# Rotary halves exchanged by copies, keys projected once, and the low-rank gate in four column groups

## What was changed

The rotation by matmul goes: ScalarE copies the four 32-partition quarters of the bank crosswise into a second tile, then the whole bank, and VectorE does its three passes from there; the sign has moved into the table of sines. The two attention key heads are projected in one job instead of two doubled ones; VectorE writes the second arrangement (heads exchanged) with two half-tile additions. The gate projection of 16 columns takes 16 float32 matmuls on unsplit weights, four column groups in turn; the four partial sums are added in the gate's second matmul, whose weights stand four times in SBUF, and the row of ones is set at the start of the stage instead of at the head of the mixing stage. The cut diff, in the order definitions, job list, TensorE, ScalarE, VectorE:

```diff
--- before.py
+++ after.py
-    freq = np.stack([10000.0 ** (-(p % 32) * 2 / 64), 1 / 10000.0 ** ((p % 32) / 31), np.zeros(P) + (p >= 31)], 1)
+    sign = np.where(p % 64 < 32, -1, 1)
+    freq = np.stack([sign * 10000.0 ** (-(p % 32) * 2 / 64), sign / 10000.0 ** ((p % 32) / 31), np.zeros(P) + (p >= 31)], 1)
...
-        GWB = [SMALL[0:17, 32 + 128 * l:160 + 128 * l] for l in range(LAYERS)]
+        GWB = [SMALL[:, 32 + 128 * l:160 + 128 * l] for l in range(LAYERS)]
...
+        HALVES = [STAT[:, i, :] for i in range(4)]
...
+        def quarters(w, c0, m, dst, reads, **more):
+
+            return job("G", [[cols(w, c0, m)]], None, dst, m=m, reads=reads, **more)
...
+        def turned_halves(jobs, cos, sin):
+
+            return followed([dict(j, how="halves") for j in jobs],
+                            lambda j: dict(kind="N", chunks=[], of=j, cos=cos, sin=sin, by="dve", how="turn"))
...
-            jobs = with_rope([feat(w, 128 * i, src, z(AQ + i)) for i in range(4)]
-                             + [twice(w, 512 + 64 * g, src, z(AK + g)) for g in range(2)],
-                             ROT64, ROPE[:, 0, :], ROPE[:, 1, :])
-            jobs += with_rope([feat(w, 1280 + 128 * i, src, z(RQ + i)) for i in range(4)],
-                              ROT64, ROPE[:, 2, :], ROPE[:, 3, :])
+            jobs = turned_halves([feat(w, 128 * i, src, z(AQ + i)) for i in range(4)]
+                                 + [feat(w, 512, src, z(AK), swapped=z(AK + 1))], ROPE[:, 0, :], ROPE[:, 1, :])
+            jobs += turned_halves([feat(w, 1280 + 128 * i, src, z(RQ + i)) for i in range(4)],
+                                  ROPE[:, 2, :], ROPE[:, 3, :])
...
-            jobs += [feat(w, 3072, src, Z[0:16, GAT, :], m=16)]
+            jobs += [quarters(w, 3072, 16, z(GAT), [x[:, k, :].bitcast(F32) for x in (HI, LO) for k in range(KD)],
+                              how="gates", l=l)]
...
-                                    k=[half(AK + t // 2, h, k0 * B, n) for h in range(2)], bias=WINDOW[:, 2 * B - n:2 * B],
+                                    k=[half(AK + (t // 2 + h) % 2, h, k0 * B, n) for h in range(2)], bias=WINDOW[:, 2 * B - n:2 * B],
...
-                    load(GWB[l][0:16, :], io["gla_gate_w"][l])
+                    for a in range(4):
+                        load(GWB[l][32 * a:32 * a + 16, :], io["gla_gate_w"][l])
...
+                    elif j["kind"] == "G":
+                        w, nk = slot(j["chunks"][0])
+                        if s == "odd_in":
+                            pe.wait_ge(x_shifted, 2 * KD)
+                        n = len(j["reads"])
+                        for k0 in range(0, n, 4):
+                            for q in range(4):
+                                ins = mm(bank[32 * q:32 * q + m, :], w[:, (k0 + q) % nk, 0:m], j["reads"][k0 + q],
+                                         start=(k0 == 0), stop=(k0 == n - 4))
...
                 def gate_logits():
-                    pe.wait_ge(gla_to_pe, me.after(gla_to_pe))
...
-                        ins = mm(bank[:, tt * B:tt * B + B], Z[0:17, GAT, tt * B:tt * B + B], GWB[l], start=True, stop=True)
+                        ins = mm(bank[:, tt * B:tt * B + B], Z[:, GAT, tt * B:tt * B + B], GWB[l], start=True, stop=True)
...
+                    elif how == "halves":
+                        if n_halves[0] >= 4:
+                            act.wait_ge(halves_used, n_halves[0] - 3)
+                        to = HALVES[n_halves[0] % 4]
+                        n_halves[0] += 1
+                        for q in range(4):
+                            other = 32 * (q ^ 1)
+                            fn(to[32 * q:32 * q + 32, :], bank[other:other + 32, :], ACT.Copy).then_inc(me.signals(act_step), 1)
+                        fn(j["dst"], bank, ACT.Copy).then_inc(me.signals(acc_free_act), 1)
+                    elif how == "gates":
+                        act.wait_ge(gates_open, j["l"] + 1)
+                        for q in range(4):
+                            r = slice(32 * q, 32 * q + m)
+                            fn(j["dst"][r, :], bank[r, :], ACT.Copy).then_inc(me.signals(act_step if q < 3 else acc_free_act), 1)
...
+            def turned_by_halves(j):
+                d, to = j["of"]["dst"], HALVES[n_halves[0] % 4]
+                n_halves[0] += 1
+                dve.wait_ge(acc_free_act, j["of"]["evicted"])
+                dve.wait_ge(*me.last)
+                tt(to, to, j["sin"], ALU.mult).then_inc(me.signals(dve_step), 1)
+                tt(d, d, j["cos"], ALU.mult).then_inc(me.signals(dve_step), 1)
+                dve.wait_ge(*me.last)
+                if "swapped" in j["of"]:
+                    for a in range(2):
+                        r, o = slice(64 * a, 64 * a + 64), slice(64 - 64 * a, 128 - 64 * a)
+                        tt(j["of"]["swapped"][o, :], d[r, :], to[r, :], ALU.add).then_inc(me.signals(dve_step), 1)
+                    dve.wait_ge(*me.last)
+                tt(d, d, to, ALU.add).then_inc(me.signals(halves_used), 1)
...
-                def gate_input():
-                    nc.vector.tensor_copy(GTMP[0:16, :], z(GAT)[0:16, :]).then_inc(me.signals(dve_step), 1)
-                    dve.wait_ge(*me.last)
-                    nc.vector.memset(z(GAT)[0:32, :], 1.0).then_inc(me.signals(dve_step), 1)
-                    dve.wait_ge(*me.last)
-                    nc.vector.tensor_copy(z(GAT)[0:16, :], GTMP[0:16, :]).then_inc(me.signals(gla_to_pe), 1)
...
-                gate_input()
...
+                    nc.vector.memset(SMALL[:, 32:288], 0.0).then_inc(me.signals(dve_step), 1)
...
                     if s == "proj":
+                        nc.vector.memset(z(GAT), 1.0).then_inc(me.signals(gates_open), 1)
```

More of the change, by code:

```diff
@@ L315, in build @@
         sq_ready, sq_used, rstd_ready, normed = sem("sq_ready"), sem("sq_used"), sem("rstd_ready"), sem("normed")
+        halves_used, gates_open, x_shifted = sem("halves_used"), sem("gates_open"), sem("x_shifted")
         gla_to_act, gla_to_pe, gla_act = sem("gla_to_act"), sem("gla_to_pe"), sem("gla_act")
@@ L740, in split_chunks @@
                         c += 1
-                    n_jobs += j["kind"] != "M"
+                    n_jobs += j["kind"] not in ("M", "N")
             return got
@@ L764, in _ @@
             pool.wait_ge(pe_met, 1)
+            pool.wait_ge(dve_met, 1)
             with nc.allow_non_contiguous_dma(reason="small operands, a feature to a partition"):
@@ L911, in linear @@
                 for j in jobs:
+                    if j["kind"] == "N":
+                        continue
                     bank = begin(j["by"])
@@ L1375, in shifted_late @@
                 act.wait_ge(lo_ready, lows + k + 1)
-                fn(X[:, k, :], X[:, k, :], ACT.Identity, bias=LNB[:, n, k:k + 1], scale=1.0).then_inc(me.signals(act_step), 1)
+                fn(X[:, k, :], X[:, k, :], ACT.Identity, bias=LNB[:, n, k:k + 1], scale=1.0).then_inc(me.signals(x_shifted), 1)
             def inputs(tiles, added=False, first=0):
@@ L1407, in gelu @@
                 fn(GELUED[:, n % 2, :], CONVED[:, n % 2, :], ACT.Gelu_apprx_tanh).then_inc(me.signals(gelu_ready), 1)
-            n_gelu = [0]
+            n_gelu, n_halves = [0], [0]
             def linear(jobs, l, tail=None, late=None, hold=False):
@@ L1799, in rope @@
                 tt(d, d, RT, ALU.add).then_inc(me.signals(dve_step), 1)
+            def turned_by_halves(j):
[12 more added lines that the diff above has]
+                tt(d, d, to, ALU.add).then_inc(me.signals(halves_used), 1)
+            n_halves = [0]
             def squared(n, squares):
@@ L1873, in linear @@
                         squared(j["n"], tail)
+                    if j["kind"] == "N":
+                        turned_by_halves(j)
+                        continue
                     if j["by"] != "dve":
                         me.emptied_by(j["by"])
+                        j["evicted"] = me.emptied["act"]
                         if j["how"] == "conv":
```

## The computation

```python
h = rms_norm(x, pre_gain) * (1.0 + scale) + shift
proj = h @ w_in                                   # 1024 x 3088, all float32
(aq, ak, av, ag, rq, rk, rv, rg, gq, gk, gv, gg, ga) = jnp.split(proj, IN_SPLITS, axis=-1)
# widths 512, 128, 128, 512, 256, 256, 256, 256, 128, 128, 256, 256, 16
aq, ak = rotary(aq, 8 heads of 64), rotary(ak, 2 heads of 64)
rq, rk = rotary(rq, 4 heads of 64), rotary(rk, 4 heads of 64)

def apply_rotary(x, positions, inv_freq):
    x1, x2 = jnp.split(x, 2, axis=-1)
    return jnp.concatenate([x1 * cos - x2 * sin, x2 * cos + x1 * sin], axis=-1)

gate_logits = ga @ gla_gate_w + gla_gate_b        # 16 x 128
log_a = jax.nn.log_sigmoid(gate_logits) / 16.0
```

## The kernel as it stood

| what | value |
|---|---|
| time, median of 3 runs | 2366.85 us (2365.8 to 2369.49) |
| profiled execution: its own time | 2369.79 us |
| profiled execution: span | 2367.9 us |
| TensorE busy with matmuls | 2107.7 us, 89% of the span |
| VectorE busy | 1179.5 us, 50% |
| ScalarE busy | 922.9 us, 39% |
| chain of waits, share of TensorE | 76% |

### Profiler output for the unedited kernel

How to read it: one execution, slowest core, us unless ns; L and a number is a source line. 1 busy time by engine, 2 the same in 40 slices (tenths; PEclk the granted TensorE clock), 3 DMA queues, 4 the chain that set the end, 5 groups by cost and what they waited for, 6 DMA issues and landing times.

```text
span 2367.9 us, 25463 instructions
## 1 busy us (share of the span) xinstructions
PE 2107.7 (89%) x10111; PEld 1585.3 (67%) x10111; DVE 1179.5 (50%) x1747; ACT 922.9 (39%) x1671; POOL 9.8 (0%) x22
## 2 busy tenths in 40 slices
PE   5999988899888899677799999799778888999997
PEld 1786556577476688355588888578545566888885
DVE  4533853632873422764655543522366656555434
ACT  3233644322754232454433222333356644332223
POOL 1000000000000000000000000000000000000000
PEclk8999879999869899888899999999878998999998
DMA  7332422123202433002233333244210022333331
GB/s 239 109 81 63 143 89 72 45 74 88 72 12 70 132 89 89 1 1 75 63 98 98 98 92 98 60 105 103 93 37 1 2 63 62 98 98 98 92 98 51
DMA packets 322915, 186.58 MB, mean 79 GB/s; under 512 B 45455, under 2 KB 313757, under 8 KB 321597
## 3 DMA queue, kind: packets, MB, share of 16 engines
q1 hardware_dynamic: 317005, 168.51, 25.0%
q10 hardware_dynamic: 4976, 14.36, 1.7%
q0 software_dynamic: 816, 2.09, 0.3%
HBM read 182.67 MB, written 2.27 MB: 78 GB/s over the span
## 4 chain that ended last, share of the span: by engine, by line
PE 76%; DVE 15%; ACT 5%; issue 2%; DMA 1%; ACTq 0%; DVEq 0%; SPq 0%
PE PS L859 20%; PE PS L861 20%; PE PS L860 20%; PE PS L1001 3%; PE PS L988 3%; PE PS L1016 2%; DVE SE L1919 1%; DVE WLO L1849 1%; PE PS L1159 1%; DVE X L1835 1%; DVE X L1818 1%; PE PS L917 1%; PE PS L952 1%; DVE LO L1826 1%; ACT WHI L1401 1%
## 5 line engine op out<-in xcount | busy, mean ns | idle before, releaser
L859 PE MATMUL PS<-HI,WHI 128*128 128x512 f32 x1802 | 732.1, 406 | 97.1 <-DVE LO L1824 46.7
L860 PE MATMUL PS<-LO,WHI 128*128 128x512 f32 x1802 | 713.6, 396 | 0.0
L861 PE MATMUL PS<-HI,WLO 128*128 128x512 f32 x1802 | 713.2, 396 | 0.0
L1849 DVE TENSOR_TENSOR WLO<-RING,WHI 128x1024 fp32r<-128x1024 f32 (+3 forms) x285 | 331.4, 1164 | 606.0 <-ACT WHI L1401 606.0
L859 PEld LDWEIGHTS PS<-HI,WHI 128*128 128x128 f32 x1802 | 345.5, 192 | 196.9 <-issue 93.9
L860 PEld LDWEIGHTS PS<-LO,WHI 128*128 128x128 f32 x1802 | 346.6, 192 | 74.0 <-issue 5.5
L861 PEld LDWEIGHTS PS<-HI,WLO 128*128 128x128 f32 x1802 | 345.7, 192 | 74.8
L1401 ACT ACTIVATE WHI<-RING 128x1024 fp32r<-128x1024 f32 (+3 forms) x285 | 286.4, 1006 | 232.3 <-PE PS L861 207.2
L1442 ACT ACTIVATE Z<-PS 128x512 f32<-128x512 f32 (+1 forms) x110 | 65.7, 597 | 319.2 <-PE PS L861 319.2
L859 PE MATMUL PS<-HIDDEN,WHI 128*128 128x512 f32 x352 | 137.9, 392 | 0.6 <-PE PS L861 0.6
L860 PE MATMUL PS<-HIDDEN,WHI 128*128 128x512 f32 x352 | 137.0, 389 | 0.0
(11 more groups left out here) (300 smaller groups left out, 2158.5 us busy)
## 6 DMA issues: line engine op xcount, KB each, us to landing
RING<-in_ffn_w_up SPq DMA_DIRECT2D x88, 512.0 KB, 3.8
RING<-in_w_in SPq DMA_DIRECT2D x46, 512.0 KB, 3.8
RING<-in_w_mod SPq DMA_DIRECT2D x32, 512.0 KB, 4.5
RING<-in_ffn_w_down SPq DMA_DIRECT2D x32, 512.0 KB, 3.5
RING<-in_ev_w_in SPq DMA_DIRECT2D x30, 512.0 KB, 3.9
RING<-in_w_out SPq DMA_DIRECT2D x16, 512.0 KB, 4.6
RING<-in_ffn_w_down SPq DMA_DIRECT2D x16, 384.0 KB, 3.1
RING<-in_od_w_in SPq DMA_DIRECT2D x11, 512.0 KB, 3.8
```

Source lines behind the costliest of these rows:

```text
L859: mm(bank, WHI[i2][:, i, :], hi, start=(k == 0), stop=False)
L860: mm(bank, WHI[i2][:, i, :], lo, start=False, stop=False)
L861: return mm(bank, WLO[i2][:, i, :], hi, start=False, stop=last)
L1849: tt(WLO[i2][:, 0:nk, :], raw, WHI[i2][:, 0:nk, :], ALU.subtract).then_inc(me.signals(w_split), 1)
```

## Measured

Change in run time: -0.44%.

The changed kernel takes 2356.78 us (median of 4 runs, 2356.36 to 2358.59), beside 2367.61 us of the kernel before on the same chip: a ratio of 0.9956, 95% interval 0.9938 to 0.9973. That is 10.8 us less where 26 us less was forecast. The profiled executions differ by 12.7 us (2367.9 and 2355.2 us).

The account below looks back on a forecast made before the run. TensorE was taken to bind the first-projection stage. Per layer 8.9 (rotations) + 5.45 (key projection) + 1.3 (mixing stage) - 2.5 (wait) = 13.2 us, 26 us in two layers: 2340 us, range 2327 to 2354.

Parts of the forecast that it names:

- What was removed: First-projection stage, per layer: ten rotations (8.9 us) and one of two key projections (5.45 us) leave TensorE's chain.
- The wait behind the first two projections: First-projection stage: TensorE waits behind the two interleaved projections, which end about 2 us apart; some 2.5 us a layer.
- The step that failed: Rotary projections: next weights stand some 4.9 us after a projection's end, inside 5.45 us; TensorE waits only behind the first two.
- has room: First-projection stage: VectorE keeps three passes and has room; no time was counted for it.
- The copies' distance: ScalarE, ahead of each rotary eviction: copies 0.50 us apart, five of them before the upper weight part.
- The gate: Gate projection, 5.45 us, becomes 16 products at 0.37 us each, about 5.9 us; no gain counted.
- The mixing stage: At its head three VectorE steps on the gate leave the chain, one of them with 0.49 us: about 1.3 us.
- strongest way to slower: Quarter copies of 1 us delay weights (about 12 us a layer), gate products run serially (8 us more): about 2375 us; slower: 0.03.

Follow-up runs that it names:

- its four variants: Changed kernel with each group's last turn one projection later (2349.14 us); upper weight part ahead of copies (2351.31 us); both (2335.11 us); rotation by matmul put back (2357.0 us).

## Review

### Why the prediction missed

The direction was right and the size was not: 26 us less were forecast and 10.8 us came. The main cause is an order of work. TensorE needs the next projection's weights in an upper part from ScalarE and a lower part from VectorE, and the new work (quarter copies on ScalarE, turns, that is the passes with sine and cosine, on VectorE) stood ahead of them. With all copies and turns kept, but ScalarE making the upper part ahead of the copies and VectorE the lower part ahead of a group's last turn, the kernel took 2335.11 us; the profiled span was 20.1 us shorter than that of the changed kernel, and the rotary projections of the two layers 11.1 and 8.9 us. So copies and turns cost time only where they stand ahead of the weights.

- **What was removed** was sized rightly. The forecast took 8.9 us of rotations and 5.45 us of one key projection from the chain of each layer; with the order mended, the rotary projections are 15.5 and 14.5 us shorter than before the change, and 1.0 us of the first figure is the clock, which rose earlier there.
- **The wait behind the first two projections**, which are interleaved, was seen and sized rightly as a wait: 2.5 us forecast, 2.7 us in each layer of the trace. Its price was not: the clock fell to its lower level behind it, and for a while the products came 0.43 us apart instead of 0.23 us, about 1.7 us more in each layer. This price is not a fixed one: with a group's last turn one projection later, the same wait in layer 1 was followed by no lower clock.
- **The step that failed is the one that lets TensorE wait "only" behind the first two projections and says that VectorE "has room".** The attention queries and keys are one group of rotary projections, the retention ones the other. VectorE has room on the average, but it works through its list in order. In the middle of a group it makes the next lower weight part and then turns the projection before. At the end of a group two turns stand in a row ahead of the next weights, and the second of them needs copies that ScalarE has only just begun. The trace of the changed kernel shows the keys' turn in VectorE's time from 101.15 to 104.61 us and the lower part only behind it, while its upper part had been ready at 102.07 us. TensorE waited 2.4 us behind the first group and 1.0 us behind the second, in each layer, with another stretch of lower clock in one of them. With the last turn put one projection later these two waits vanished, the rotary projections were 4.9 us shorter in each layer, and the kernel took 2349.14 us, where the changed kernel took 2356.78 us. The Trainium skill says the same of the engines in "TensorE: Matmul & The Clock Gate" (Architectural detail): ScalarE's and VectorE's queues are strictly first in, first out. The trace agrees: the lower part, which could have begun at 102.07 us, began at 104.53 us, behind the turn, and TensorE lost 2.4 us by it.
- **The copies' distance** was a term mis-sized. It was taken as 0.50 us, from a whole copy followed by a weight part; copies behind one another start 0.61 us apart. The weights stand 5.25 us after a projection's end instead of 4.9 us. It is still inside the 5.45 us, so it cost little by itself.
- **The gate** was taken as no gain, 5.9 us for 5.45 us, from products at the start that also went over four column groups at 0.37 us each. The row was read without its clock: those products ran for the most part at the lower level (granted clock 0.50 from 30 to 36 us and from 45 to 50 us), the gate at the upper one (1.00). Its 16 products took 3.56 us, 0.22 us each, a quarter of the 0.86 us of one rotation; the projections behind the rotary ones, with the gate among them, are 1.7 us shorter in each layer. The Trainium skill's "TensorEngine Tiling (Array Packing)" (When to Use Tiling) gives four column tiles for a stationary width of 32; the trace bears the factor out, 0.86 to 0.22 us.
- **Small terms that were left out.** Setting the row of ones for the gate now stands ahead of the first input tile and costs 0.50 us in each layer. The mixing stage gained 1.3 us in layer 0, as forecast, and 0.5 us in layer 1. Some 1.3 us at the start are the early products of the modulation, which took 11.5 us instead of 10.0, at a clock that stayed at its lower level for longer (0.50 instead of 0.85 from 50 to 52 us); among the changed kernel and its four variants the first projection began between 60.2 and 62.7 us, so this term scatters and is not laid to the change.

Together: two layers with 14.4 us removed make 28.7 us; 12.2 us of waits, 5.1 us of lower clock in three stretches and some 1.5 us more, most of it at the edges of the stops, take back all but 9.9 us; gate and mixing stage add 5.2 us, and the row of ones and the start take 2.4 us.

The forecast's strongest way to slower, copies of 1 us and gate products one after the other, did not come about: the copies took 0.59 us, and the gate's groups ran side by side.

### What to carry to other kernels

Work that moves from the bottleneck to an engine with room must be placed, not only counted: look at what stands behind it in that engine's order, above all at the ends of groups, where a regular alternation breaks. Where one engine both evicts results and prepares the next operands, see what waits for each: here putting the operands first paid in full only once the other engine's order was mended too (2351.31 us with it alone, 2335.11 us with both). An exchange of one busy engine's microsecond against five short instructions elsewhere is only worth its saving if the bottleneck's next input does not queue behind them; here that question decided 20 us. And a price read from a row needs the clock of that row beside it.

### What the runs showed of the hardware

A copy of 32 partitions x 512 on ScalarE took 0.59 us and one of 128 x 512 took 0.60 us: a copy cut in quarters by partitions cost four times as much. The waits of 2.7 us in both layers, and that of 2.4 us in one of the two, were followed by a stretch at the lower clock in the middle of a stage that otherwise ran at the upper one; where the order was mended no such stretch was left in this part. Not each such wait had it: the 2.4 us in layer 1 did not, nor did the 2.7 us in layer 1 with the last turns later (1.00 behind it). The Trainium skill puts it so in "TensorE: Matmul & The Clock Gate" (What's actually happening): "the default state is throttled, and activity releases the throttle." The trace agrees: 1.00 throughout the busy 31.7 us before the change, 0.88 in the 14 us with the second wait in layer 0 of the changed kernel.
